# Building the gate matrices of a product-key expert layer: one second-key matrix of four on ScalarE, products written to PSUM with tokens interleaved

## The chip, the cores and the metric

One core of a Trainium2 chip runs the whole program, in fp32. The metric is the device time of one execution in microseconds (us). Differences are judged between medians of repeated runs.

## What is computed

An encoder block for 1024 tokens of width 1024: two attention branches, gating and an output projection, then a product-key expert layer (16384 experts of one neuron each, 8 heads, 16 experts per head) and a last RMS norm. Only the expert layer matters here. For each token it finds 128 pairs of a head's first and second key (i1, i2, each 0 to 127) with a softmax gate each, and computes

```python
e_idx = i1 * PEER_NKEYS + i2
...
a = jnp.einsum('cd,chkd->chk', xk, u)
w = gk * jax.nn.gelu(a, approximate=False)
...
return jnp.einsum('chk,chkd->cd', w, vv)
```

where u and vv are rows of two tables of 16384 x 1024, taken at e_idx.

## The kernel before

The eight tiles of 128 tokens are treated in two ways. Tiles 0 to 4 are "slotted": GpSimd gathers single rows of both tables (L1611), VectorE forms the dot product (L1530) and adds the weighted row (L1545). There are 640 such slots, and they are spread over the other stages. Tiles 5 to 7 (384 tokens) are "dense": every expert is computed for every token, block by block (128 blocks of 128 experts), and the result is multiplied by a gate matrix that is zero at the experts which a token did not choose. So the dense part has two stages.

**The build stage** makes that gate matrix: for each of the 384 tokens a 128 x 128 matrix, indexed by second key (partition) and first key (column). It runs in 96 batches (NBATCH) of 4 tokens (TB). Per batch:

- VectorE, `dense()` from L1500: one tensor_tensor makes the four first-key matrices e1 (L1510: 1 where the column number equals i1, the 128 slots of the token on the partitions), and four tensor_scalar, one for each token, make the second-key matrices e2 (L1513: the gate where the column number equals i2). e1 and e2 have two buffers each, so batch q waits for the products of batch q - 2 (`wait_full(dve, ("gm", q - 2))`). The fourth tensor_scalar counts up s_e.
- TensorE, `gate_matrix(q)`, L920: four matmuls e2.T @ e1 of 128 x 128 into one PSUM bank, 512 columns, one token after the other. Each fp32 matmul is two records in the trace, so a batch is 8 records. It waits for the bank (six rotate) and for s_e.
- ScalarE, `dense()`, L1162: one copy of the bank into a staging buffer. The staging buffer is ordered by first key and then token (16 tokens, SUB), so consecutive elements that the copy writes lie 16 elements, 64 bytes, apart.
- SP, L632: after each 4 batches a store of a staging buffer (1 MB, three of them rotate) to g_scratch in DRAM.

**The block stage** follows: TensorE computes the scores of a block (L929), ScalarE its GELU (L1169), VectorE multiplies by the gates of that block (L1523), which two big loads bring back from g_scratch (L623), and TensorE multiplies by the value rows (L937). TensorE starts it when all 96 copies are done (`wait_free(pe, *LAST_GM)`).

How many expert slots come after each step is a plan that `schedule()` works out from costs written by hand (`dense_steps()`); the change leaves those costs as they are, so the slots stay after the same batches.

The tables iota (column numbers) and idxT hold what the comparisons need: idxT[:, tt, 0 / 1 / 2, t] is the first key, the second key and the gate of token t of dense tile tt, with the slot on the partition.

Of the kernel before, what the change touches and what calls it, by code (L numbers as in the profile page):

```python
# [20 lines left out]
ALU = mybir.AluOpType  # L21
ACT = mybir.ActivationFunctionType
AX = mybir.AxisListType.X

P = 128
# [9 lines left out]
DENSE = SIZES[-1]  # L35
# [4 lines left out]
TB = 4  # L40
NBATCH = DT // TB
SUB = 16
# [165 lines left out]
def encoder_kernel(nc, x, g_mix, b_gate, q_norm_g, k_norm_g, rel_bias, sink, g_ffn, peer_u, peer_v, g_final,  # L208
# [19 lines left out]
    with ExitStack() as ctx:  # L228
        def sb(name, shape, dt=F32):
            return ctx.enter_context(nc.sbuf_tensor(name, shape, dt))  # L230

        def sem(name):
            return ctx.enter_context(nc.semaphore(name))
# [7 lines left out]
        arena = sb("arena", [P, 7168])  # L241
# [8 lines left out]
        iota = sb("iota", [P, P])  # L250
# [21 lines left out]
        bias = arena[:, 4096:7168].rearrange("p (h n) -> p h n", h=NH)  # L272
# [42 lines left out]
        gfin = sb("gfin", [P, D])  # L315
        wide = gwide[:, :, :, :].rearrange("p a k n -> p (a k n)")
        idxT = arena[:, 4096:4096 + 384 * DENSE].rearrange("p (t c n) -> p t c n", t=DENSE, c=3)
        e1 = arena[:, 2048:3072].rearrange("p (b t n) -> p b t n", b=2, t=TB)
        e2 = arena[:, 3072:4096].rearrange("p (b t n) -> p b t n", b=2, t=TB)
        staged = [kv[:, 0:2048], kv[:, 2048:4096], wide[:, 0:2048]]  # L320
# [58 lines left out]
        s_yr = sem("s_yr")  # L379
        s_gfin = sem("s_gfin")  # L380
        s_e = sem("s_e")
        s_gw = [sem(f"s_gw{i}") for i in range(3)]
        s_gc = [sem(f"s_gc{i}") for i in range(2)]
        s_blk = [sem(f"s_blk{i}") for i in range(NRING)]
# [36 lines left out]
        def bank(key):  # L421
            return ps[:, BANKS[SLOT[key][0]], :]

        def wait_full(eng, key):
            b, u = SLOT[key]
            eng.wait_ge(s_full[b], u + 1)

        def freed(ins, key):
            return ins.then_inc(s_free[SLOT[key][0]], 1)
# [24 lines left out]
        def wait_free(eng, *ks):  # L454
            for b in range(NBK):
                uses = [SLOT[k][1] for k in ks if SLOT[k][0] == b]
                if uses:
                    eng.wait_ge(s_free[b], max(uses) + 1)
# [224 lines left out]
        def _(pe):  # L683
            def claim(key):
                b, u = SLOT[key]
                if u:
                    pe.wait_ge(s_free[b], u)
                return bank(key)

            def full(ins, key):  # L690
                ins.then_inc(s_full[SLOT[key][0]], 1)
# [6 lines left out]
            o = claim(("vec",))  # L698
            full(pe.transpose(o[:, 0:24], vrow[:], ident[0:24, 0:24]), ("vec",))
            pe.wait_ge(s_rbb, 1)  # L700
            for h in range(NH):
                o = claim(("line", h))
# [211 lines left out]
            def gate_matrix(q):  # L914
                if q == 0:
                    wait_free(pe, *[("gt", tt) for tt in range(DENSE)])
                o = claim(("gm", q))
                pe.wait_ge(s_e, q + 1)
                for k in range(TB):
                    ins = pe.matmul(o[:, k * P:(k + 1) * P], e2[:, q % 2, k, :], e1[:, q % 2, k, :], start=True, stop=True)  # L920
                full(ins, ("gm", q))

            def scores_of_block(b):
# [17 lines left out]
            def dense():  # L941
                for q in range(NBATCH):
                    gate_matrix(q)
                    yield
                wait_free(pe, *LAST_GM)
                for b in range(NB + 2):
                    if b < NB:
                        scores_of_block(b)
                    if b >= 2:
                        rows_of_block(b - 2)  # L950
                    yield
# [9 lines left out]
        def _(act):  # L961
# [26 lines left out]
            for p in range(NT + 2):  # L988
                if 1 <= p <= NT:
                    q, T = p - 1, ORDER[p - 1]  # L990
                    key = ("kv", q)
                    wait_full(act, key)
                    o = bank(key)
# [4 lines left out]
                if p >= 2:  # L998
                    q, T = p - 2, ORDER[p - 2]
# [152 lines left out]
                    yield from stage(g)  # L1152

            def dense():
                for q in range(NBATCH):
                    u, r = divmod(q, SUB // TB)
                    key = ("gm", q)
                    wait_full(act, key)
                    if r == 0 and u >= 3:
                        act.wait_ge(s_gw[u % 3], 16 * (u // 3))  # L1160
                    dst = staged[u % 3].rearrange("p (i t) -> p t i", t=SUB)[:, r * TB:(r + 1) * TB, :]
                    freed(act.copy(dst, bank(key).rearrange("p (t i) -> p t i", t=TB)), key)  # L1162
                    yield
                for b in range(NB + 2):
                    if b < NB:
                        act.wait_ge(s_at, b + 1)
                        if b >= 3:
                            act.wait_ge(s_dv, b - 2)
                        act.activation(pw[b % 3], ps[:, 4 + b % 2, 0:DT], ACT.Gelu).then_inc(s_gl, 1)  # L1169
                    yield  # L1170
# [26 lines left out]
            for g in range(GROUPS):  # L1197
                merge(g, front(g), slots)
            merge(GROUPS, dense(), slots)
            for _ in slots:  # L1200
                pass
# [5 lines left out]
        def _(dve):  # L1207
# [64 lines left out]
            for p in range(NT + 1):  # L1272
# [4 lines left out]
                if 1 <= p <= NT:  # L1277
                    q = p - 1
# [221 lines left out]
            def dense():  # L1500
                for tt in range(DENSE):
                    key = ("gt", tt)
                    wait_full(dve, key)
                    freed(dve.tensor_copy(idxT[:, tt, :, :], bank(key)[:, 0:3 * P].rearrange("p (c n) -> p c n", c=3)), key)
                wait_free(dve, *[("gt", tt) for tt in range(DENSE)])
                for q in range(NBATCH):
                    tt, t0 = divmod(q * TB, P)
                    if q >= 2:
                        wait_full(dve, ("gm", q - 2))
                    dve.tensor_tensor(e1[:, q % 2, :, :], iota[:].unsqueeze(1).to_broadcast([P, TB, P]),  # L1510
                                      idxT[:, tt, 0, t0:t0 + TB].unsqueeze(2).to_broadcast([P, TB, P]), ALU.is_equal)
                    for k in range(TB):
                        ins = dve.tensor_scalar(e2[:, q % 2, k, :], iota[:], idxT[:, tt, 1, t0 + k:t0 + k + 1], idxT[:, tt, 2, t0 + k:t0 + k + 1],  # L1513
                                                ALU.is_equal, ALU.mult)
                    ins.then_inc(s_e, 1)
                    yield
                for b in range(NB + 2):
                    if 1 <= b <= NB:
                        c = (b - 1) // RB
                        dve.wait_ge(s_gl, b)  # L1520
                        dve.wait_ge(s_gc[c % 2], 16 * (c // 2 + 1))
                        p3 = pw[(b - 1) % 3].rearrange("p (u n) -> p u n", u=NSUB)
                        dve.tensor_tensor(p3, p3, gchunk[c % 2][:, :, (b - 1) % RB, :], ALU.mult).then_inc(s_pm, 1)  # L1523
                    yield
# [64 lines left out]
            for g in range(GROUPS):  # L1589
                merge(g, front(g), slots)  # L1590
            merge(GROUPS, dense(), slots)
            for _ in slots:
                pass
# [75 lines left out]
```

## Time and profile before

| what | value |
|---|---|
| median of 3 runs | 3513.6 us (3512.6 to 3515.96) |
| time of the profiled execution | 3505.45 us |
| its span, first to last instruction | 3503.3 us |
| build stage, first e1 to the issue of the last store | 1886.4 to 2072.3 us |
| mean granted TensorE clock over the span | 0.909 of 2.4 GHz |

Engines are named PE (TensorE), PEld (its weight loads), DVE (VectorE), ACT (ScalarE), POOL (GpSimd) and SP (the queue that issues DMAs). A row of a timeline gives start, duration, engine, line, operation, out<-in, shape, and in brackets how long the engine had been idle and what ended it; "x4" merges four instructions. Instructions of one engine that follow without a wait overlap a little, so the cost of one more is the distance of the starts, not its duration.

### The profile page before, as it was taken

What the parts mean: (1) busy time and instruction counts of PE and PEld (TensorE: products, weight loads), DVE (VectorE), ACT (ScalarE), POOL (GpSimd) and SP (SyncE); (2) the same over time, 40 slices, a digit from 0 to 9 for tenths busy, and PEclk for the clock granted to TensorE, in tenths of its full rate; (3) what the DMA queues carried; (4) which work ended last, traced back from release to release, by engine and by line L of the source; (5) the groups of instructions that cost most, each with busy time, mean ns of one, the idle gap of its engine ahead of it and who ended that gap; (6) DMA issues with size and microseconds to landing.
All of it is one profiled execution on the core that took longest, in us unless ns stands there. A gap on an engine that the chain in (4) does not pass through costs nothing.

```text
span 3503.3 us, 34423 instructions
## 1 busy us (share of the span) xinstructions
PE 2882.6 (82%) x11282; PEld 1902.2 (54%) x11282; DVE 2503.4 (71%) x5152; ACT 621.7 (18%) x1181; POOL 1436.5 (41%) x1284
## 2 busy tenths in 40 slices
PE   7877888867877859895833669989899999899993
PEld 6776666755666637554522555545454555454551
DVE  3317776799866898887899977756566666666667
ACT  2311531123411125310102530000000000000000
POOL 0000445214552145576111116645465555555654
PEclk9988899888998969997866889999999999999997
DMA  5245779846797458799433469999999999999996
GB/s 180 88 186 180 253 242 388 307 168 207 265 408 289 157 205 281 252 412 412 161 115 107 183 236 405 407 370 354 376 401 393 380 393 355 366 393 385 372 369 229
DMA packets 290189, 1018.66 MB, mean 291 GB/s; under 512 B 28963, under 2 KB 69179, under 8 KB 271836
## 3 DMA queue, kind: packets, MB, share of 16 engines
q0 software_dynamic: 184320, 671.17, 51.3%
q1 hardware_dynamic: 105692, 345.30, 26.3%
q8 instruction: 91, 1.49, 0.2%
q14 instruction: 86, 0.70, 0.1%
HBM read 978.60 MB, written 37.75 MB: 290 GB/s over the span
## 4 chain that ended last, share of the span: by engine, by line
PE 39%; DVE 13%; DMA 7%; issue 3%; SPq 1%; POOL 1%; ACT 1%; DVEq 0%; POOLq 0%; ACTq 0%
PE ps L929 17%; PE ps L937 17%; DMA vbuf<-in_peer_v_dram,idx 2%; DMA wbuf<-in_peer_v_dram 2%; DVE arena L1513 2%; DVE hcur L1545 2%; DVE arena L1510 1%; PE ps L810 1%; DVE ubuf L1530 1%; DMA kv<-in_peer_v_dram 1%; SPq L612 1%; PE ps L778 1%; PE ps L920 1%; PE ps L847 1%; PE ps L795 1%
## 5 line engine op out<-in xcount | busy, mean ns | idle before, releaser
L1611 POOL DMA_INDIRECT ubuf<-in_peer_u_dram,idx x640 | 771.2, 1205 | 1723.5 <-DVE a L1530 1216.3
L1545 DVE SCALAR_TENSOR_TENSOR hcur<-vbuf,w,hcur 128x1024 f32<-128x1024 f32 x640 | 823.5, 1287 | 54.6 <-DMA vbuf<-in_peer_v_dram,idx 52.4
L1530 DVE CUSTOM_DVE_ANT_0 ubuf<-ubuf,xn 128x1024 f32<-128x1024 f32 x640 | 779.7, 1219 | 30.2 <-DMA ubuf<-in_peer_u_dram,idx 29.2
L1611 POOL DMA_INDIRECT vbuf<-in_peer_v_dram,idx x640 | 665.1, 1039 | 316.2 <-issue 189.2
L929 PE MATMUL ps<-qxT,wbuf 128*128 128x384 f32 x1376 | 463.6, 491 | 28.6 <-DMA wbuf<-in_peer_v_dram 27.3
L929 PEld LDWEIGHTS ps<-qxT,wbuf 128*128 128x128 f32 x1376 | 263.8, 192 | 232.8 <-issue 44.5
L937 PE MATMUL ps<-wbuf,arena 128*128 128x512 f32 x780 | 347.8, 596 | 7.7 <-DVE arena L1523 7.7
L888 PE MATMUL ps<-qxT,wbuf 128*128 128x256 f32 (+2 forms) x1024 | 246.5, 398 | 18.7 <-DMA gwide<-in_skt_dram 18.0
L937 PEld LDWEIGHTS ps<-wbuf,arena 128*128 128x128 f32 x780 | 149.1, 191 | 182.8 <-issue 158.0
L847 PE MATMUL ps<-gwide,wbuf 128*128 128x256 f32 (+2 forms) x1024 | 245.6, 396 | 2.7 <-ACT oT L1066 2.7
L929 PE MATMUL ps<-qxT,kv 128*128 128x384 f32 x672 | 225.4, 489 | 10.7 <-DMA kv<-in_peer_v_dram 10.7
L888 PEld LDWEIGHTS ps<-qxT,wbuf 128*128 128x128 f32 x1024 | 182.7, 202 | 66.1 <-DMA gwide<-in_skt_dram 20.1
L847 PEld LDWEIGHTS ps<-gwide,wbuf 128*128 128x128 f32 x1024 | 185.8, 202 | 54.8 <-ACT oT L1066 4.3
L1169 ACT ACTIVATE arena<-ps 128x384 f32<-128x384 f32 x86 | 42.1, 490 | 855.5 <-PE ps L929 855.5
L778 PE MATMUL ps<-kv,qxT 128*128 128x512 f32 x256 | 146.8, 706 | 54.0 <-ACT arena L1043 41.0
L929 PEld LDWEIGHTS ps<-qxT,kv 128*128 128x128 f32 x672 | 128.3, 191 | 110.2 <-issue 20.6
L810 PE MATMUL ps<-kv,arena 128*128 128x64 f32 x1376 | 178.1, 280 | 2.3 <-ACT arena L1061 2.3
L810 PEld LDWEIGHTS ps<-kv,arena 128*128 128x128 f32 x1376 | 174.2, 202 | 2.9 <-ACT arena L1061 2.9
L920 PE MATMUL ps<-arena 128*128 128x128 f32 x768 | 123.0, 314 | 63.4 <-DVE arena L1513 63.4
L864 PE MATMUL ps<-wbuf,gwide 128*128 128x256 f32 x512 | 122.0, 403 | 60.1 <-DMA wbuf<-in_wpk_dram 39.6
L920 PEld LDWEIGHTS ps<-arena 128*128 128x128 f32 x768 | 109.0, 221 | 77.7 <-issue 77.7
L853 PE MATMUL ps<-oT,wbuf 128*128 128x256 f32 (+2 forms) x512 | 128.0, 395 | 26.4 <-DMA wbuf<-in_wpk_dram 26.4
(200 smaller groups left out, 3280.1 us busy)
## 6 DMA issues: line engine op xcount, KB each, us to landing
wbuf<-in_wpk_dram SPq DMA_DIRECT2D x114, 1024.0 KB, 6.6
wbuf<-in_ut_dram SPq DMA_DIRECT2D x86, 512.0 KB, 6.9
wbuf<-in_peer_v_dram SPq DMA_DIRECT2D x86, 512.0 KB, 9.4
kv<-in_ut_dram SPq DMA_DIRECT2D x42, 512.0 KB, 6.8
kv<-in_peer_v_dram SPq DMA_DIRECT2D x42, 512.0 KB, 9.3
g_scratch<-kv SPq DMA_DIRECT2D x16, 1024.0 KB, 3.8
gwide<-g_scratch SPq DMA_DIRECT2D x4, 3072.0 KB, 41.4
arena<-g_scratch SPq DMA_DIRECT2D x4, 3072.0 KB, 38.2
```

What stands on the lines that cost most here:

```text
L778: ins = pe.matmul(ps[:, 6 * (a % 2) + b, :], q, kaT[:, b * 512:(b + 1) * 512], start=True, stop=True)
L810: ins = pe.matmul(ps[:, 4 + tile % 2, (n % NH) * HD:(n % NH + 1) * HD], pt[:, (b - lo) * P:(b - lo + 1) * P], vab[:, b, kind * P + half * ...
L847: ins = pe.matmul(o[:, 0:n * P], w[:, k, cols], nT[:, k, 0:n * P], start=k == 0, stop=k == DK - 1)
L853: ins = pe.matmul(o[:, 0:n * P], w[:, 4 * br + k, cols], oT[:, 4 * br + k, 0:n * P], start=k == 0, stop=k == 3)
L864: ins = pe.matmul(o[:, 0:WC], mixT[:, k, tt * P:(tt + 1) * P], w[:, k, :], start=k == 0, stop=k == DK - 1)
L888: ins = pe.matmul(o[:, 0:n * P], w[:, k, (i % 2) * P:(i % 2 + 1) * P], qxT[:, k, 0:n * P], start=k == 0, stop=k == DK - 1)
L920: ins = pe.matmul(o[:, k * P:(k + 1) * P], e2[:, q % 2, k, :], e1[:, q % 2, k, :], start=True, stop=True)
L929: ins = pe.matmul(ps[:, 4 + b % 2, 0:DT], w[:, k, :], qxT[:, k, 0:DT], start=k == 0, stop=k == DK - 1)
L937: ins = pe.matmul(ps[:, DBANK[tt] + j, :], pw[b % 3][:, tt * P:(tt + 1) * P], v[:, j * 512:(j + 1) * 512], start=b == 0, stop=b == NB - 1)
L1530: dve.tensor_tensor_reduce(ubuf[n % NU][:], ubuf[n % NU][:], xn[:, b, :], 1.0, 0.0, ALU.mult, ALU.add, a16[:, n // TOPK % 2, k:k + 1]).the ...
L1545: dve.scalar_tensor_tensor(out=h, in0=vbuf[n % NV][:], scalar=w16[:, n // TOPK % 2, n % TOPK:n % TOPK + 1], in1=h, op0=ALU.mult, op1=ALU.a ...
L1611: pool.indirect_dma_start(rows[n % ring][:], None, table[:, :], bass.IndirectOffsetOnAxis(indices[:, n:n + 1], 0)).then_inc(landed[n % rin ...
```

## The change

For three of the four tokens of a batch nothing changes in how e2 is made. For the fourth, ScalarE makes it in two activations: away = |i2 - column|, and then Relu(gate - gate * away), which is the gate where the distance is 0 and 0 elsewhere, as gates are positive and distances whole numbers. VectorE makes minus the gates once, ahead of the stage (`minus`). TensorE waits for a new semaphore, s_e_last, next to s_e. ScalarE makes away three batches ahead and the matrix two batches ahead, between the wait for the products of batch q and the copy of batch q.

The four matmuls of a batch write their 128 columns four elements (16 bytes) apart, so that a bank holds, for each first key, the four tokens side by side. The copy then reads the bank in order and writes runs of four elements (16 bytes) that are 64 bytes apart. What the staging buffer holds is the same as before.

```diff
--- before.py
+++ after.py
@@ -315,6 +315,8 @@
         gfin = sb("gfin", [P, D])
         wide = gwide[:, :, :, :].rearrange("p a k n -> p (a k n)")
         idxT = arena[:, 4096:4096 + 384 * DENSE].rearrange("p (t c n) -> p t c n", t=DENSE, c=3)
+        minus = arena[:, 5248:5248 + 128 * DENSE].rearrange("p (t n) -> p t n", t=DENSE)
+        away = arena[:, 5632:5888].rearrange("p (b n) -> p b n", b=2)
         e1 = arena[:, 2048:3072].rearrange("p (b t n) -> p b t n", b=2, t=TB)
         e2 = arena[:, 3072:4096].rearrange("p (b t n) -> p b t n", b=2, t=TB)
         staged = [kv[:, 0:2048], kv[:, 2048:4096], wide[:, 0:2048]]
@@ -379,6 +381,9 @@
         s_yr = sem("s_yr")
         s_gfin = sem("s_gfin")
         s_e = sem("s_e")
+        s_idxT = sem("s_idxT")
+        s_away = sem("s_away")
+        s_e_last = sem("s_e_last")
         s_gw = [sem(f"s_gw{i}") for i in range(3)]
         s_gc = [sem(f"s_gc{i}") for i in range(2)]
         s_blk = [sem(f"s_blk{i}") for i in range(NRING)]
@@ -916,8 +921,9 @@
                     wait_free(pe, *[("gt", tt) for tt in range(DENSE)])
                 o = claim(("gm", q))
                 pe.wait_ge(s_e, q + 1)
+                pe.wait_ge(s_e_last, q + 1)
                 for k in range(TB):
-                    ins = pe.matmul(o[:, k * P:(k + 1) * P], e2[:, q % 2, k, :], e1[:, q % 2, k, :], start=True, stop=True)
+                    ins = pe.matmul(o.rearrange("p (i t) -> p t i", t=TB)[:, k, :], e2[:, q % 2, k, :], e1[:, q % 2, k, :], start=True, stop=True)
                 full(ins, ("gm", q))
 
             def scores_of_block(b):
@@ -1152,14 +1158,39 @@
                     yield from stage(g)
 
             def dense():
+                def column(q):
+                    return divmod(q * TB + TB - 1, P)
+
+                def distance(q):
+                    tt, t = column(q)
+                    if q >= 2:
+                        act.wait_ge(s_e_last, q - 1)
+                    act.activation(away[:, q % 2, :], iota[:], ACT.Abs, scale=-1.0, bias=idxT[:, tt, 1, t:t + 1]).then_inc(s_away, 1)
+
+                def last_of(q):
+                    tt, t = column(q)
+                    act.wait_ge(s_away, q + 1)
+                    act.activation(e2[:, q % 2, TB - 1, :], away[:, q % 2, :], ACT.Relu, scale=minus[:, tt, t:t + 1],
+                                   bias=idxT[:, tt, 2, t:t + 1]).then_inc(s_e_last, 1)
+
+                act.wait_ge(s_idxT, 1)
+                distance(0)
+                distance(1)
+                last_of(0)
+                last_of(1)
+                distance(2)
                 for q in range(NBATCH):
                     u, r = divmod(q, SUB // TB)
                     key = ("gm", q)
                     wait_full(act, key)
+                    if q + 2 < NBATCH:
+                        last_of(q + 2)
+                    if q + 3 < NBATCH:
+                        distance(q + 3)
                     if r == 0 and u >= 3:
                         act.wait_ge(s_gw[u % 3], 16 * (u // 3))
-                    dst = staged[u % 3].rearrange("p (i t) -> p t i", t=SUB)[:, r * TB:(r + 1) * TB, :]
-                    freed(act.copy(dst, bank(key).rearrange("p (t i) -> p t i", t=TB)), key)
+                    dst = staged[u % 3].rearrange("p (i t) -> p i t", t=SUB)[:, :, r * TB:(r + 1) * TB]
+                    freed(act.copy(dst, bank(key).rearrange("p (i t) -> p i t", t=TB)), key)
                     yield
                 for b in range(NB + 2):
                     if b < NB:
@@ -1503,13 +1534,14 @@
                     wait_full(dve, key)
                     freed(dve.tensor_copy(idxT[:, tt, :, :], bank(key)[:, 0:3 * P].rearrange("p (c n) -> p c n", c=3)), key)
                 wait_free(dve, *[("gt", tt) for tt in range(DENSE)])
+                dve.tensor_scalar(minus, idxT[:, :, 2, :], -1.0, None, ALU.mult).then_inc(s_idxT, 1)
                 for q in range(NBATCH):
                     tt, t0 = divmod(q * TB, P)
                     if q >= 2:
                         wait_full(dve, ("gm", q - 2))
                     dve.tensor_tensor(e1[:, q % 2, :, :], iota[:].unsqueeze(1).to_broadcast([P, TB, P]),
                                       idxT[:, tt, 0, t0:t0 + TB].unsqueeze(2).to_broadcast([P, TB, P]), ALU.is_equal)
-                    for k in range(TB):
+                    for k in range(TB - 1):
                         ins = dve.tensor_scalar(e2[:, q % 2, k, :], iota[:], idxT[:, tt, 1, t0 + k:t0 + k + 1], idxT[:, tt, 2, t0 + k:t0 + k + 1],
                                                 ALU.is_equal, ALU.mult)
                     ins.then_inc(s_e, 1)
```

## Rows read from the trace of the kernel before

**Rows 1.** The page: busy time of the engines, and the chain that ended last, by line.
```profile
PE 2882.6 (82%) x11282; PEld 1902.2 (54%) x11282; DVE 2503.4 (71%) x5152; ACT 621.7 (18%) x1181; POOL 1436.5 (41%) x1284
...
PE ps L929 17%; PE ps L937 17%; DMA vbuf<-in_peer_v_dram,idx 2%; DMA wbuf<-in_peer_v_dram 2%; DVE arena L1513 2%; DVE hcur L1545 2%; DVE arena L1510 1%; PE ps L810 1%; DVE ubuf L1530 1%; DMA kv<-in_peer_v_dram 1%; SPq L612 1%; PE ps L778 1%; PE ps L920 1%; PE ps L847 1%; PE ps L795 1%
```

**Rows 2.** Busy time of each engine in three stretches (span; PE, PEld, DVE, ACT, POOL).
```profile
1886.40:2072.20 185.80, 123.04 (x768) 108.97 (x768) 178.91 (x509) 101.68 (x98) 18.04 (x17) 0.88 0.47 179
2072.20:2100.00 27.80, 19.80 (x53) 10.88 (x54) 9.44 (x14) 1.52 (x4) 8.46 (x8) 0.83 1.00 351
2100.00:3480.00 1380.00, 1311.76 (x3532) 673.97 (x3530) 911.76 (x1204) 71.27 (x157) 790.94 (x699) 0.98 0.98 376
```

**Rows 3.** Groups of instructions in the build stage (busy, mean ns, idle before, releaser).
```profile
L920 PE MATMUL ps<-arena 128*128 128x128 f32 x768 | 123.0, 314 | 63.4 <-DVE arena L1513 63.4
...
L1513 DVE TENSOR_SCALAR arena<-iota,arena 128x128 f32<-128x128 f32 x384 | 106.2, 337 | 0.0
L1162 ACT COPY kv<-ps 128x512 f32<-128x512 f32 x64 | 66.7, 1047 | 68.6 <-PE ps L920 68.6
L1510 DVE TENSOR_TENSOR arena<-iota,arena 128x512 f32<-128x512 f32 x96 | 65.5, 683 | 7.0 <-PE ps L920 6.8
...
L1545 DVE SCALAR_TENSOR_TENSOR hcur<-vbuf,w,hcur 128x1024 f32<-128x1024 f32 x9 | 11.5, 1276 | 0.0
```

**Rows 4.** Timeline of two batches of the build stage, TensorE at full clock.
```profile
1908.14 0.68 DVE L1510 TENSOR_TENSOR arena<-iota,arena 128x512 f32<-128x512 f32 x1
...
1908.75 1.11 DVE L1513 TENSOR_SCALAR arena<-iota,arena 128x128 f32<-128x128 f32 x4
...
1909.77 0.68 DVE L1510 TENSOR_TENSOR arena<-iota,arena 128x512 f32<-128x512 f32 x1
1909.97 0.97 PEld L920 LDWEIGHTS ps<-arena 128*128 128x128 f32 x8 [0.66 <-issue]
1910.00 1.13 PE L920 MATMUL ps<-arena 128*128 128x128 f32 x8 [0.50 <-DVE arena L1513]
...
1911.17 1.04 ACT L1162 COPY gwide<-ps 128x512 f32<-128x512 f32 x1 [0.59 <-PE ps L920]
```

**Rows 5.** Timeline of the build stage around an expert slot and after it.
```profile
1961.41 1.21 DVE L1530 CUSTOM_DVE_ANT_0 ubuf<-ubuf,xn 128x1024 f32<-128x1024 f32 x1
...
1963.75 0.68 DVE L1510 TENSOR_TENSOR arena<-iota,arena 128x512 f32<-128x512 f32 x1
...
1965.61 3.76 PE L920 MATMUL ps<-arena 128*128 128x128 f32 x16 [2.84 <-DVE arena L1513]
...
1967.69 0.69 DVE L1510 TENSOR_TENSOR arena<-iota,arena 128x512 f32<-128x512 f32 x1 [0.61 <-PE ps L920]
...
1969.56 2.87 PE L920 MATMUL ps<-arena 128*128 128x128 f32 x16 [0.20 <-DVE arena L1513]
```

**Rows 6.** The chain that ended last, in order of time (start, us, what).
```profile
1888.31 2.06 PE ps L920 x8
...
2057.95 2.06 PE ps L920 x8
...
2071.20 1.06 ACT gwide L1162
...
2077.40 17.81 DMA gwide<-g_scratch
```

**Rows 7.** Groups of ScalarE's instructions over the whole span.
```profile
L1123 ACT COPY qxT<-ps 128x512 f32<-128x512 f32 x16 | 9.3, 584 | 12.5 <-PE ps L876 12.4
...
L1096 ACT ACTIVATE arena<-ps,vcol 128x128 f32<-128x128 f32 x16 | 5.9, 367 | 48.3 <-PE ps L847 48.3
...
L1148 ACT ACTIVATE arena<-arena 128x128 f32<-128x128 f32 x8 | 2.5, 309 | 157.8 <-DVE arena L1466 157.8
```

**Rows 8.** Timeline of ScalarE: two instructions that follow without a wait.
```profile
62.23 0.28 ACT L981 COPY arena<-ps 128x128 f32<-128x128 f32 x1
62.38 0.31 ACT L982 ACTIVATE arena<-ps 128x128 f32<-128x128 f32 x1
```

## The prediction

> **What bounds the kernel now.** The page comes first. TensorE is busy for 82% of the span, and lines 929 and 937 hold 34% of the chain that ended last; lines 1510, 1513 and 920, the build stage, hold some 4% [rows 1]. As a share of busy time is an average over stages, I then read the stretches. In the 185.8 us of the build stage VectorE is busy for 178.9, TensorE for 123.0 and ScalarE for 101.7 us. From 2100 us on TensorE is busy for 1311.8 of 1380 us [rows 2]. So VectorE sets the build stage, and TensorE all that follows. As the block stage starts only when the gate matrices are done, a microsecond taken from the build stage comes off the end.
>
> The groups of the stage give its make-up: 96 tensor_tensor (0.683 us), 384 tensor_scalar (0.337 us), 9 pairs of expert instructions. VectorE waited for TensorE for 6.8 us in all, TensorE for VectorE for 63.4 us, and ScalarE for TensorE [rows 3]. Two views of the timeline show a batch. With TensorE at its full 2.4 GHz, VectorE goes from one tensor_tensor to the next in 1.63 us: 0.61 to the first tensor_scalar and 1.02 for the four, 0.255 each. The last ends at 1909.86, TensorE works from 1910.00 to 1911.13, and ScalarE's copy starts at 1911.17: from VectorE's end to full products are 1.31 us. VectorE may begin batch q + 2 only then, and has 0.23 us to spare (1911.17 against 1911.40, one period of 1.63 after 1909.77) [rows 4]. After an expert slot (2.34 us on VectorE) TensorE has been idle for 2.84 us, and two batches take 3.76 us instead of about 2.3; this is the lower clock of 1.2 GHz (granted 0.88 over the stage, rows 2), and VectorE then waits 0.61 us [rows 5]. The chain in order of time has 12 such batches of 2.06 us or close to it (first and last shown), in which TensorE and not VectorE is on the path [rows 6].
>
> **The change part by part.**
>
> *VectorE makes three matrices instead of four.* 96 x 0.255 = 24.5 us less [rows 4], 1.375 us for a batch. Not all of it is kept:
> - In the 12 cold batches the path runs through TensorE, so 12 x 0.255 = 3.1 us are not earned. With VectorE faster, more of the cold batches come on the path: in the episode shown the one between 1967.69 and 1969.56 caused no wait, and would. One or two more for each of eight slots are 2 to 4 us. I take 5 us for both, between 3.1 and 7.
> - In the warm batches the loop over two buffers comes close: VectorE's new batch takes 1.72 - 0.255 = 1.465 us from start to the last matrix, the products 1.31, together 2.775 us for two batches, or 1.388 against VectorE's 1.375. TensorE's added wait on s_e_last stands behind the wait on s_e, in front of its weight loads, and all later batches are queued behind it. No row shows a wait that is already met; between nothing and the whole 0.14 us that TensorE now takes to start [rows 4] I take 0.04, as most of that is the signal itself. That makes 1.408 us, so 0.033 x 76 = 2.5 us lost (1 to 6).
>
> *minus*, one tensor_scalar of 384 columns before the stage: between the 0.337 us for 128 and the 0.683 us for 512 [rows 3], taken as 0.45 us. The first activations wait for it, but the first batch needs them only after a tensor_tensor and three tensor_scalar.
>
> *ScalarE's two activations.* An activation of 128 columns without operands per partition takes 0.309 us, with one such bias 0.367 us [rows 7]. So the distance (bias) costs about 0.37, and Relu (bias and scale) 0.43; at the least 0.31, at the most 0.5 each. They lie beside VectorE's work if ScalarE keeps up. Queued behind them on ScalarE is the copy of batch q, which frees the bank for TensorE five batches later and lets SP store; neither is near. The matrix for batch q + 2 is ready about 0.5 us after batch q, when VectorE still needs 0.9.
>
> *The copy* now takes 1.047 us for 512 columns [rows 3]; a copy of 512 columns from PSUM to long runs takes 0.584 [rows 7]. Reading and computing are alike, so the 64-byte steps of the writing are what costs. Runs of four elements lie between: 0.584 to 1.047. I take 0.65, nearer to the first, as three of four steps are then to the neighbour. The Trainium skill ("SBUF — State Buffer", Specifications) says that SBUF has lines of 16 bytes, and that two hits in a line are needed for the full rate; by that it would be the 0.584, and nothing in the sum changes, as no run here shows runs of four. ScalarE's batch is then 0.43 + 0.37 + 0.65 = 1.45 us of durations; following instructions start 0.13 us before the one ahead ends (0.28 against 0.15) [rows 8], so two overlaps leave 1.19. That is under VectorE's 1.41, with 0.22 to spare. The last copy is on the path [rows 6], and it gets shorter by 0.4 us.
>
> *The strided products* are the one cost with no row near it: all matmuls here write columns side by side. Eight weight loads take 0.97 us, the last about 0.19, so a pass of 128 columns goes on every 0.111 us, 267 cycles at 2.4 GHz for 128 columns [rows 4]. TensorE thus delivers one column in two of its cycles, not in one. From below the price is nothing (a gain is excluded, as the same columns are written); from above I take twice the time, 0.222 us a pass, what the half clock makes of it [rows 5]. I take nothing, since at half the column rate a write has two cycles. The Trainium skill says otherwise ("PSUM — Partial Sum Buffer", Specifications): lines of 8 bytes, and any pattern that is not contiguous slows matmuls significantly; by that the sum would be near the first rival's.
>
> *Sum:* -24.5 + 5 + 2.5 + 0.45 - 0.4 = -17 us. Stores, gate loads, block loads and expert slots stay the same and move up with the stage; the gate load of 17.8 us after it [rows 6] starts earlier by as much. Against the profiled execution of 3505.45 us (span 3503.3 and 2.15 around it) this is 3488.5. The median of the runs shown lies 8.15 us higher, so I forecast 3513.6 - 17 = 3496.6 us, and from 3492 to 3505 by the bounds above (at best 3.1 + 1 + 0.3 lost and 0.4 won, -20.5; at worst 7 + 6 + 0.7 lost, -10.8, and 2 us more where ScalarE comes late).
>
> **The rivals.**
> - *Strided writes stretch the matmuls* (slower). If a pass takes 0.222 us, the products take 1.31 + 8 x 0.111 = 2.20 us, and each batch goes as the cold ones go now: (1.465 + 2.20) / 2 = 1.83 us, against (185.8 - 8 x 2.34) / 96 = 1.74 now [rows 2, 5]. 96 x 0.09 = 9 us more, 3522 us. It decides from about 1.74 x 2 - 1.465 = 2.0 us for the products, 0.2 us a pass, 1.8 times. For it: nothing hides it, and TensorE's spare time is 0.5 us a batch [rows 4]. Against it: the two cycles a column. This is the rule of "PSUM — Partial Sum Buffer" in the Trainium skill. A pass stretched by a third gives 1.54 us for the batch and a gain of some 5 to 9 us.
> - *The copy does not get shorter* (the change does half of what it says). If runs of four cost like single elements, ScalarE needs 0.43 + 0.37 + 1.047 - 0.26 = 1.59 us a batch, and 1.85 if nothing overlaps. The expert slots, in which it is idle, let it catch up at 1.59; at 1.85 it sets the pace: 96 x 1.85 = 178 us and the pauses it can't use, no change, about 3511 us. For it: ScalarE's margin is only 0.22 us. Against it: the contiguous copy at 0.584.
>
> **How the numbers follow.** About 0.2% (7 us) is what a measurement of this kernel can tell from no change. The forecast has 0.62, the strided writes at nearly double 0.21, a partial stretch 0.07 (half of it a gain over 7 us), the long copy 0.10 (most of it within 7 us). So faster 0.66, same 0.13, slower 0.21. The range goes from 3489, the best case less the 3.4 us by which the runs shown differ, to 3524, which takes in the doubled pass; beyond lies a pass that also doubles at the low clock. The likeliest case alone has 3492 to 3505.
>
> **What would show it.** In the profile after: the build stage at about 169 us instead of 185.8; line 1513's group with 288 instructions at 0.337; TensorE's batch of eight still at 1.13 us when warm (2 us or more: the first rival); the copy near 0.6 (1.05: the second); VectorE waiting for TensorE in many more batches than 12, each for little; ScalarE's idle time before the two activations still put down to TensorE. The forecast is wrong if the stretch of eight matmuls grows past 1.6 us, if ScalarE has no idle time left, or if the block stage, 1380 us from 2100 on, does not simply move up.

## The result, and the profile after

| kernel | median of 6 runs | runs |
|---|---|---|
| before | 3514.81 us | 3512.6 to 3529.23 |
| changed | 3490.52 us | 3485.5 to 3495.92 |

The ratio is 0.9926 with a 95% interval of 0.9906 to 0.9945: 24.3 us less by the medians, where 17 were forecast. A second measurement of the same two kernels, on another occasion, gave 3495.21 us (6 runs) against 3515.57 us (11 runs) and a ratio of 0.9949 (0.9929 to 0.9969). A single run thus tells little, and most of what follows is read from the build stage in the trace, which repeats within 1 us: 185.9 us before, 162.0 and 162.6 us in two profiles of the changed kernel (the second profile is of the second measurement).

The page of the changed kernel (busy time of the engines; chain that ended last, by line), beside [rows 1]:

```profile
PE 2882.5 (83%) x11282; PEld 1901.0 (55%) x11282; DVE 2479.4 (71%) x5057; ACT 641.3 (18%) x1373; POOL 1433.8 (41%) x1284
...
PE ps L935 17%; PE ps L943 17%; PE ps L926 3%; DMA wbuf<-in_peer_v_dram 2%; DMA vbuf<-in_peer_v_dram,idx 2%; DVE hcur L1577 2%; PE ps L815 1%; SPq L617 1%; DMA kv<-in_peer_v_dram 1%; PE ps L783 1%; DVE ubuf L1562 1%; PE ps L852 1%; PE ps L800 1%; PE ps L893 1%; DMA gwide<-g_scratch 0%
```

Line 926 (920 before) is the products. The chain gives them 3%, where before they and the two lines of VectorE had 4% together. This is a change of book-keeping: what ended TensorE's waits is now shown as "issue" rather than as VectorE, as the wait for VectorE is no longer the last one before the instruction.

The build stage and what follows, beside [rows 2] (span; PE, PEld, DVE, ACT, POOL; then granted clock, DMA share, GB/s):

```profile
1886.35:2048.34 161.99, 120.70 (x768) 106.80 (x768) 154.26 (x413) 121.70 (x290) 18.22 (x17) 0.90 0.54 205
...
2076.00:3460.00 1384.00, 1315.81 (x3532) 675.74 (x3531) 910.14 (x1202) 71.29 (x157) 789.24 (x699) 0.98 0.98 375
```

The stage is 23.9 us shorter (23.3 with the second profile). VectorE is busy for 154.3 of 162.0 us (178.9 of 185.8 before), so it still sets the stage; TensorE is busy for 120.7, ScalarE for 121.7. The granted clock is 0.90, 0.88 before. The stage of the second profile, in which TensorE is busy for 121.3 us:

```profile
1882.90:2045.50 162.60, 121.28 (x768) 107.53 (x768) 154.29 (x413) 121.70 (x290) 18.27 (x17) 0.89 0.54 204
```

What follows the stage takes 1436.8 us to the end of the span, 1431.0 before, so that of the 23.9 us 18.2 arrive at the end of these two profiles. It need not be a cost of the change: the two profiles below whose VectorE makes all four matrices with two buffers and 8 slots, as before, have 1437.6 us (interleaved products alone) and 1437.3 us (the run with extra matmuls).

The groups of the stage, beside [rows 3]:

```profile
L926 PE MATMUL ps<-arena 128*128 128x128 f32 x768 | 120.7, 311 | 42.8 <-issue 38.6 <-ACT arena L1173 3.9
...
L1545 DVE TENSOR_SCALAR arena<-iota,arena 128x128 f32<-128x128 f32 x288 | 81.8, 339 | 0.0
L1542 DVE TENSOR_TENSOR arena<-iota,arena 128x512 f32<-128x512 f32 x96 | 65.6, 684 | 7.7 <-PE ps L926 7.5
L1173 ACT ACTIVATE arena<-arena 128x128 f32<-128x128 f32 x96 | 47.2, 493 | 38.9 <-PE ps L926 32.8
L1168 ACT ACTIVATE arena<-iota,arena 128x128 f32<-128x128 f32 x96 | 37.0, 386 | 4.2 <-DVE arena L1537 4.2
L1193 ACT COPY kv<-ps 128x512 f32<-128x512 f32 x64 | 36.0, 562 | 0.0
```

96 tensor_scalar are gone. The strided products take 0.311 us in the mean (0.314 before). Relu with two operands per partition takes 0.493 us, the distance with one 0.386 us, and the copy 0.562 us in place of 1.047. VectorE's waits for TensorE are 7.5 us (6.8 before).

A warm batch in the timeline, beside [rows 4]:

```profile
1908.38 0.85 DVE L1545 TENSOR_SCALAR arena<-iota,arena 128x128 f32<-128x128 f32 x3
...
1909.13 0.50 ACT L1173 ACTIVATE arena<-arena 128x128 f32<-128x128 f32 x1
1909.14 0.69 DVE L1542 TENSOR_TENSOR arena<-iota,arena 128x512 f32<-128x512 f32 x1
...
1909.33 1.13 PE L926 MATMUL ps<-arena 128*128 128x128 f32 x8 [0.24 <-issue]
1909.53 0.39 ACT L1168 ACTIVATE arena<-iota,arena 128x128 f32<-128x128 f32 x1
1909.75 0.85 DVE L1545 TENSOR_SCALAR arena<-iota,arena 128x128 f32<-128x128 f32 x3
1909.82 0.56 ACT L1193 COPY gwide<-ps 128x512 f32<-128x512 f32 x1
...
1910.50 0.49 ACT L1173 ACTIVATE arena<-arena 128x128 f32<-128x128 f32 x1
1910.52 0.69 DVE L1542 TENSOR_TENSOR arena<-iota,arena 128x512 f32<-128x512 f32 x1
```

VectorE's period is 1.38 us here (1909.14 to 1910.52) and 1.37 in the mean of the six from 1906.40 on; it never waits. Its last matrix ends at 1909.23 and TensorE starts at 1909.33, 0.10 us later; before, it was 0.14. The eight records take 1.13 us, as with side-by-side writes. ScalarE works from 1909.13 to 1910.38 and begins again at 1910.50, so 0.12 us a batch are left to it.

Around an expert slot, beside [rows 5]:

```profile
1914.63 1.22 DVE L1562 CUSTOM_DVE_ANT_0 ubuf<-ubuf,xn 128x1024 f32<-128x1024 f32 x1
...
1916.97 0.68 DVE L1542 TENSOR_TENSOR arena<-iota,arena 128x512 f32<-128x512 f32 x1
...
1918.53 1.13 PE L926 MATMUL ps<-arena 128*128 128x128 f32 x8 [2.58 <-issue]
...
1919.90 4.66 PE L926 MATMUL ps<-arena 128*128 128x128 f32 x24 [0.24 <-issue]
...
1921.64 0.69 DVE L1542 TENSOR_TENSOR arena<-iota,arena 128x512 f32<-128x512 f32 x1 [0.47 <-PE ps L926]
```

TensorE pauses for 2.58 us (2.84 before), and the first batch after the pause still takes 1.13 us. The low clock comes only with the next ones (three batches in 4.66 us). This is so after 5 of the 8 slots in this profile, and after 2 of 8 in the second profile of the same kernel; after the others the first batch runs at the low clock, all or part of it. The kernel before has it too, after 2 of its 8 slots; [rows 5] show one of the other six. One of the two:

```profile
1922.11 1.13 PE L920 MATMUL ps<-arena 128*128 128x128 f32 x8 [2.84 <-DVE arena L1513]
...
1923.73 3.56 PE L920 MATMUL ps<-arena 128*128 128x128 f32 x16 [0.50 <-DVE arena L1513]
```

### The profile page after: what moved, and what is told of

Read it like the earlier page. It is cut to its first block, busy times and chain, and to the rows that moved or that the text cites. A ratio compares the mean times of both kernels' runs of the same rounds, so it can differ in the third digit from the quotient of the medians.

```text
span 3485.1 us, 34594 instructions
## 1 busy us (share of the span) xinstructions
PE 2882.5 (83%) x11282; PEld 1901.0 (55%) x11282; DVE 2479.4 (71%) x5057; ACT 641.3 (18%) x1373; POOL 1433.8 (41%) x1284
## 4 chain that ended last, share of the span: by engine, by line
PE 42%; DVE 9%; DMA 7%; issue 4%; SPq 1%; ACT 1%; POOL 1%; DVEq 0%; POOLq 0%; ACTq 0%
PE ps L935 17%; PE ps L943 17%; PE ps L926 3%; DMA wbuf<-in_peer_v_dram 2%; DMA vbuf<-in_peer_v_dram,idx 2%; DVE hcur L1577 2%; PE ps L815 1%; SPq L617 1%; DMA kv<-in_peer_v_dram 1%; PE ps L783 1%; DVE ubuf L1562 1%; PE ps L852 1%; PE ps L800 1%; PE ps L893 1%; DMA gwide<-g_scratch 0%
## 5 line engine op out<-in xcount | busy, mean ns | idle before, releaser
L852 PEld LDWEIGHTS ps<-gwide,wbuf 128*128 128x128 f32 x1024 | 185.9, 202 | 54.7 <-ACT oT L1072 4.3
L926 PE MATMUL ps<-arena 128*128 128x128 f32 x768 | 120.7, 311 | 42.8 <-issue 38.6
L869 PEld LDWEIGHTS ps<-wbuf,gwide 128*128 128x128 f32 x512 | 102.9, 202 | 75.7 <-DMA wbuf<-in_wpk_dram 37.7
```

The source lines that it names most:

```text
L852: ins = pe.matmul(o[:, 0:n * P], w[:, k, cols], nT[:, k, 0:n * P], start=k == 0, stop=k == DK - 1)
L869: ins = pe.matmul(o[:, 0:WC], mixT[:, k, tt * P:(tt + 1) * P], w[:, k, :], start=k == 0, stop=k == DK - 1)
L926: ins = pe.matmul(o.rearrange("p (i t) -> p t i", t=TB)[:, k, :], e2[:, q % 2, k, :], e1[:, q % 2, k, :], start=True, stop=True)
```

## The experiments

The stage below is always from VectorE's first comparison to the issue of the last store.

### One half: the interleaved products and the short copy alone

The kernel before, with

```diff
-                    ins = pe.matmul(o[:, k * P:(k + 1) * P], e2[:, q % 2, k, :], ...
+                    ins = pe.matmul(o.rearrange("p (i t) -> p t i", t=TB)[:, k, :], e2[:, q % 2, k, :], ...
```

and the copy of the change.

> VectorE makes all four second-key matrices again; the products are still written with tokens interleaved and the copy is the short one. My theory (strided products cost nothing here, and VectorE's instructions set the build stage): eight records of the products still take 1.13 us when warm, the copy 0.56 us, VectorE's batch 1.63 us as before, the build stage 185 to 186 us, and the time within 3 us of the kernel before. Rival (the short copy itself brings part of the gain): a stage of 175 to 182 us, 5 us or more faster. Rival (strided products are slow and the change hid it): eight records above 1.13 us and a stage longer than 186 us.

The stage of this kernel (span; busy time of PE, PEld, DVE, ACT, POOL):

```profile
1895.70:2081.00 185.30, 122.48 (x768) 108.39 (x768) 178.56 (x508) 57.77 (x98) 17.67 (x17) 0.88 0.47 179
```

The instructions of its lines 1162 and 920, the copy and the products (durations in ns, minimum, median and maximum; first and last start):

```profile
L1162 ACT COPY kv<-ps x64: 586/586/587, 1899.7 to 2073.8; 128x512 f32<-128x512 f32 x64
...
L920 PE MATMUL ps<-arena x768: 274/275/553, 1897.6 to 2080.0; 128*128 128x128 f32 x192
```

The copy takes 0.586 us, the products 0.275 us for a record as before, the stage 185.3 us. The ratio to the kernel before is 0.9998 (0.9983 to 1.0013). So the strided writes and the shorter copy together do not change the time, while VectorE makes all four matrices: it sets the stage.

### The other half: ScalarE's matrix alone

The changed kernel with the products side by side and the long copy.

> ScalarE makes the fourth matrix, but the products are written token after token and the copy is the long one (1.047 us). My theory: ScalarE then needs 0.49 + 0.39 + 1.05 less about 0.3 of overlap, some 1.62 us a batch, and becomes the bound between the expert slots; the slots let it catch up a part, so the build stage takes 164 to 172 us against 162.0 with both halves, and the time is 14 to 22 us under the kernel before. Rival (the two halves are independent, the interleaving is worth nothing): 162 us again, with VectorE's batch at 1.37 us. Rival (no overlap on ScalarE): 1.93 us a batch and a stage over 185 us, no gain.

The stage of this kernel, and then two of its copies in the timeline:

```profile
1888.40:2051.60 163.20, 121.42 (x768) 107.70 (x768) 154.80 (x414) 149.16 (x290) 18.73 (x17) 0.89 0.54 203
```

```profile
1928.94 1.03 ACT L1193 COPY gwide<-ps 128x512 f32<-128x512 f32 x1
...
1930.42 1.04 ACT L1193 COPY gwide<-ps 128x512 f32<-128x512 f32 x1
```

163.2 us, 1.2 more than with both halves, and a ratio of 0.9925 (0.990 to 0.995): this half has all the gain that can be measured. It is a little less than my theory expected, as ScalarE's batch is 1.48 us (from copy to copy, 1928.94 to 1930.42) and not 1.62. That is still more than VectorE's 1.37, but ScalarE catches up in the expert slots, of which there are 8 in 96 batches. The interleaving buys room on ScalarE, which this stage hardly needs.

### What the pauses cost: both kernels without expert slots in the stage

In the plan of both kernels:

```diff
     out[-1][-1] += total - done
+    out[-1][NBATCH] += sum(out[-1][:NBATCH])
+    out[-1][:NBATCH] = [0] * NBATCH
```

> The kernel before with the 8 expert slots of the build stage moved behind it, so that TensorE has no pause in the stage. The stage alone is read, from the first comparison of VectorE to the issue of the last store. My theory (VectorE alone sets it, 1.63 us a batch): 185.9 less 8 x 2.34 and less the waits after the slots (about 6) = 161 us, with TensorE at full clock after the first batches. Rival (waits for TensorE come elsewhere): over 164 us.

> The changed kernel with the same 8 slots moved. My theory (a warm batch loses nothing to the loop over two buffers): 1.37 us a batch, a stage of 136 to 138 us, 24 to 25 us under the same of the kernel before. As forecast (0.033 us lost in each warm batch): 1.40 us a batch and 21 to 22 us under it. If the pauses after the slots cost the changed kernel more than the kernel before, the difference here is larger than the 23.9 us with slots, by as much.

The stage of the kernel before, and then of the changed kernel, both without slots:

```profile
1885.50:2045.10 159.60, 109.99 (x768) 94.56 (x768) 158.96 (x484) 100.52 (x97) 0.54 (x1) 0.98 0.37 152
```

```profile
1883.90:2019.00 135.10, 109.96 (x768) 94.63 (x768) 133.89 (x388) 120.55 (x289) 0.06 (x1) 0.98 0.44 180
```

159.6 and 135.1 us, a difference of 24.5 us. That is 96 x 0.255 with nothing lost in the warm batches, and so against the 21 to 22 us of the forecast. (Two small terms cancel in it: the last copy is 0.5 us shorter, and at the start of the stage, while TensorE's clock is still low, VectorE waits for 1.2 us instead of 0.6.) With slots the difference is 23.9 us, or 23.3 with the second profile, so the pauses after the slots cost the changed kernel 0.6 to 1.2 us more than they cost the kernel before.

### TensorE's two waits in the other order

```diff
-                pe.wait_ge(s_e, q + 1)
                 pe.wait_ge(s_e_last, q + 1)
+                pe.wait_ge(s_e, q + 1)
```

> The changed kernel with TensorE's two waits in the other order, so that the one for VectorE comes last. Theory (the order decides when TensorE starts): it starts 0.14 us after VectorE's last matrix as in the kernel before, not 0.10, the warm batch takes 1.38 to 1.40 us in place of 1.37, and the build stage 1 to 2 us more than 162.0. Rival (a wait that is already met costs nothing in either place): 0.10 us, 1.37 us, 162 us.

The timeline of three warm batches of this kernel:

```profile
1925.26 0.85 DVE L1545 TENSOR_SCALAR arena<-iota,arena 128x128 f32<-128x128 f32 x3
...
1926.03 0.68 DVE L1542 TENSOR_TENSOR arena<-iota,arena 128x512 f32<-128x512 f32 x1
...
1926.26 1.13 PE L926 MATMUL ps<-arena 128*128 128x128 f32 x8 [0.27 <-DVE arena L1545]
...
1927.42 0.69 DVE L1542 TENSOR_TENSOR arena<-iota,arena 128x512 f32<-128x512 f32 x1
...
1928.80 0.69 DVE L1542 TENSOR_TENSOR arena<-iota,arena 128x512 f32<-128x512 f32 x1
...
1930.20 0.69 DVE L1542 TENSOR_TENSOR arena<-iota,arena 128x512 f32<-128x512 f32 x1
```

TensorE now starts 0.15 us after the last matrix (1926.11 to 1926.26), and its wait is again put down to VectorE. VectorE's period is 1.39 us (three in 1926.03 to 1930.20). The stage takes 163.3 us, 1.3 more than the first profile of the changed kernel and 0.7 more than the second. The order decides when TensorE starts, as the theory had it; in total time it can't be told (0.9956, 0.994 to 0.9971).

### The strided writes by themselves

The kernel before with extra matmuls of 512 columns to a spare bank, whose products are not used:

```diff
+                for _ in range(8):
+                    pe.matmul(s2, ident[:], m32, start=True, stop=True)
+                for _ in range(8):
+                    pe.matmul(apart, ident[:], m32, start=True, stop=True)
+                for _ in range(12):
+                    pe.matmul(s2, w16, m16, start=True, stop=True)
+                for _ in range(12):
+                    pe.matmul(apart, w16, m16, start=True, stop=True)
```

s2 writes the columns side by side, apart four elements from each other; m32 is fp32, m16 bf16. Eight more of the first kind go ahead, so that the clock is up.

> The kernel before with extra matmuls of 512 columns into a spare PSUM bank, in TensorE's idle time before the build stage: fp32 side by side (to warm, then again), fp32 with the four-element step, bf16 side by side, bf16 with the four-element step. Their products are not used. Rival (steps cost in fp32 too, and 128 columns are too few to show it): fp32 with the step well above 0.43 us. Rival (steps never cost): bf16 the same with and without.

The durations of the four lines in this order (ns; the first and the last start in us):

```profile
L878 PE MATMUL ps<-iota,ident x16: 592/593/593, 1803.1 to 1809.6; 128*128 128x512 f32 x16
...
L880 PE MATMUL ps<-iota,ident x16: 592/592/592, 1810.0 to 1816.5; 128*128 128x512 f32 x16
...
L882 PE MATMUL ps<-ident x12: 379/379/379, 1816.9 to 1819.3; 128*128 128x512 bf16 x12
...
L884 PE MATMUL ps<-ident x12: 592/634/634, 1819.5 to 1824.1; 128*128 128x512 bf16 x12
```

In fp32 sixteen records start within 6.5 us either way, 0.43 us each, and a record takes 0.592 us with and without the step. In bf16 twelve start within 2.4 us side by side, 0.22 us each, and within 4.6 us with the step (1819.5 to 1824.1), 0.42 us each: 1.9 times. The granted clock is 1.00 in all four, so 0.43 us for 512 columns is a column in two cycles of 2.4 GHz, and 0.22 us a column in one. So the step costs nothing where a column comes every two cycles, and where one comes every cycle it brings the time to that of a column every two (0.42 us). This fits the reason that the prediction gave; that it is the rate of the columns, and not something else in which the two types differ, was not tested apart.

### A third buffer

Both kinds of key matrices get a third buffer, so that VectorE waits for batch q - 3; in the changed kernel, and in the kernel before:

```diff
-                    if q >= 2:
-                        wait_full(dve, ("gm", q - 2))
+                    if q >= 3:
+                        wait_full(dve, ("gm", q - 3))
```

with e1 and e2 at q % 3 (the third in columns 0 to 1023 of the arena, which are free in this stage).

> The changed kernel with three buffers for both kinds of key matrices in place of two, so that VectorE waits for the products of batch q - 3. Theory (VectorE's waits of 7.5 us after the slots are for want of a buffer): they go nearly all, the stage takes 155 to 157 us, and the time is 5 to 7 us under the changed kernel. Rival (TensorE at the lower clock needs 1.8 us a batch and falls behind by more than one buffer): 3 us or less.

> The kernel before with three buffers for both kinds of key matrices. Theory (VectorE's waits after the slots are all for want of a buffer): its 6.8 us of waits go, the stage takes 177 to 179.5 us in place of 185.9. With both kernels free of such waits, the difference between them is what the fourth matrix costs VectorE, 24.5 us, and the short last copy: 178 less 152.5 is 25. Rival (the waits only move to another place): 183 us or more.

The stage of the changed kernel with three buffers, and then of the kernel before with three:

```profile
1893.90:2046.40 152.50, 115.67 (x768) 104.03 (x768) 152.50 (x413) 118.66 (x290) 18.25 (x17) 0.90 0.58 218
```

```profile
1886.70:2064.30 177.60, 119.71 (x768) 107.15 (x768) 177.60 (x509) 101.20 (x98) 18.17 (x17) 0.89 0.50 187
```

152.5 and 177.6 us; VectorE is busy without a gap in both, and no wait for TensorE is left in either. The waits cost the changed kernel 9.5 us, more than the theory's 5 to 7, and the kernel before 8.3, both somewhat more than the 7.5 and 6.8 us that VectorE is shown as waiting. Without them the two differ by 25.1 us, 24.5 for the matrices and some 0.5 for the last copy. So of the 25.1 the waits for TensorE at its low clock took 1.2 us back in the changed kernel (1.6 by the second pair of profiles, 162.6 and 152.7), where 5 were forecast. Some 0.6 of it falls at the start of the stage, as the runs without slots show. The kernel before with three buffers ran once (3508.0 us), so for it only the stage is read.

To see whether the shorter stage reaches the end, the changed kernel and the one with three buffers ran side by side:

> The changed kernel once more, to stand beside the next one on the same chip: a ratio of 0.991 to 0.995 to the kernel before, a build stage of 162 us.

> The changed kernel with three buffers once more, beside the changed kernel itself. Theory (the 9.5 us which the stage got shorter come off the end): 7 to 10 us under the changed kernel, a ratio of about 0.990 to the kernel before. Rival (they are lost again behind the stage): the same as the changed kernel within 3 us.

3495.21 us (0.9949, 0.9929 to 0.9969) and 3487.78 us (0.992, 0.9901 to 0.994); on the other occasion three buffers gave 0.991 (0.9889 to 0.9932). The medians differ by 7.4 us, the stage by 9.9 (162.6 against 152.7), and the intervals overlap, so the size is not settled by the totals. The two profiled executions do not show it (3489.7 us with three buffers, 3486.2 without; the stage began 10.8 us later in the former). By the medians this is the fastest version of the study: 28 to 30 us under the kernel before.

### A longer pause

```diff
                         add_row(t, n, t % 2)
+                        if 0 <= m - sum(map(sum, SLOTS[:GROUPS - 1])) < sum(SLOTS[-1][:NBATCH]):
+                            dve.tensor_scalar(arena[:, 1024:1152], iota[:], 1.0, None, ALU.mult)
```

> The changed kernel with one more tensor_scalar of 128 columns on VectorE after each of the 8 expert slots of the build stage, so that TensorE's pause there is about 2.8 us, as in the kernel before, in place of 2.58. Theory (the shorter pause is why TensorE's clock stays low for a shorter time in the changed kernel): the first batch after a slot runs at 1.2 GHz in all 8, some stretches at the low clock last 7 us again, VectorE's waits grow from 7.5 to 10 us or more, and the stage takes 166 us or more, of which 2 are the added instructions. Rival (the pause's length has nothing to do with it): waits of 7 to 8 us and a stage of about 164 us.

The stage of this kernel, and then one slot in its timeline, with the added instruction and TensorE's first batch after it:

```profile
1885.20:2049.70 164.50, 122.27 (x768) 108.55 (x768) 155.29 (x421) 121.65 (x290) 17.55 (x17) 0.88 0.53 202
```

```profile
1915.64 0.22 DVE L1612 TENSOR_SCALAR arena<-iota 128x128 f32<-128x128 f32 x1
1915.78 0.68 DVE L1542 TENSOR_TENSOR arena<-iota,arena 128x512 f32<-128x512 f32 x1
...
1917.33 1.13 PE L926 MATMUL ps<-arena 128*128 128x128 f32 x8 [2.72 <-issue]
```

The instruction delayed VectorE by only 0.14 us, so the pause became 2.72 and not 2.84 us. The waits grew to 9.2 us in 18 places, the granted clock fell to 0.88, and the stage took 164.5 us, of which 8 x 0.14 = 1.1 are the instructions. The first batch after a slot is at the low clock (all or part of it) in 7 of 8 places, the one shown being the exception, but it is so in 3 and in 6 of 8 in the two profiles of the changed kernel and in 6 of 8 in the kernel before. So the forecast that a pause as long as before brings the low clock in all 8 rested on a wrong picture of the kernel before, and the count of such places does not follow the length of the pause. What does go with it are the long stretches at the low clock, in which the products take over 2 us longer in all than at the full clock: two here (6.87 us from 1994.21 and 6.70 us from 2015.03, four batches each), none and one in the two profiles of the changed kernel, three in the kernel before. TensorE's busy time goes the same way: 120.7 and 121.3 us at 2.58 us of pause, 122.3 at 2.72, 123.0 in the kernel before at 2.84. That is the way of the theory, but with one profile at 2.72 us, and a difference of 0.6 us between two of the unchanged kernel, I call it inconclusive.

## Why the prediction was right, and where it was wrong

**Right: the bound and the main term.** VectorE set the stage, and one matrix less in four is worth 96 x 0.255 = 24.5 us: this is the difference without slots (159.6 less 135.1). What the stage gained came off the end within what the totals can tell: 24.3 us by the medians, 18 to 20 on the second occasion.

**Right: the strided products cost nothing, and the extra matmuls fit the reason given.** The batch of eight stayed at 1.13 us. Of the rule of the Trainium skill ("PSUM — Partial Sum Buffer", Specifications (TRN2)), that patterns that are not contiguous slow matmuls significantly, the runs show the part that concerns bf16 (0.22 to 0.42 us); the fp32 matmuls of this kernel are not slowed, and there the measurement decides. The first rival is out.

**Right: ScalarE keeps up**, though with less to spare than the 0.22 us of the forecast: 0.12. Relu was 0.493 us (0.43 taken, 0.5 the upper bound), the distance 0.386 (0.37), the copy 0.562 (0.65). That the three add up to 1.44 us, with 1.45 forecast, is luck: Relu's error and the copy's cancel. They overlap less than was taken, so ScalarE works 1.25 us a batch and not 1.19. The copy came out at the lower bound, the 0.584 us of a copy to long runs. "SBUF — State Buffer" of the Trainium skill (Specifications (TRN2)), with lines of 16 bytes and the full rate from two hits in a line on, would put it there, and the trace agrees. The second rival is out twice: the copy did get shorter, and with the long copy the stage is still 163.2 us.

**Wrong: two losses were put far too high**, which makes the sum 17 instead of 24. The median of 3490.5 us lies under the likeliest case (3492 to 3505) and, as a bare number, just inside the whole range (3489 to 3524). Measured against the kernel before, the time came out just below the lower end of the range (0.7% less there, 0.74% measured). By the prediction's own terms that end would lie a microsecond higher, as its best case of -20.5 us gives 3493 and not 3492.
- *The cold batches: 5 us taken, 3.1 the lower bound, 1.2 measured* (25.1 us of difference with three buffers, 23.9 with two; 1.6 by the second profiles). The step that failed is "In the 12 cold batches the path runs through TensorE, so 12 x 0.255 = 3.1 us are not earned", with 2 us for more of them to come. It took the time that TensorE spends at the low clock in the kernel before as given. In the changed kernel TensorE spends less there: its products are busy for 120.7 us (121.3 in the second profile) and not 123.0, while without slots both kernels have 110.0. If this is taken off the 3.1 us, the rest comes near the time by which VectorE's waits grew over the 6.8 us of the kernel before:

| kernel | products busy, us | less than before | 3.1 less that | VectorE's waits grew by |
|---|---|---|---|---|
| changed | 120.7 | 2.3 | 0.7 | 0.7 |
| changed, second profile | 121.3 | 1.8 | 1.3 | 1.3 |
| ScalarE's matrix alone | 121.4 | 1.6 | 1.4 | 1.3 |
| two waits in the other order | 120.7 | 2.3 | 0.8 | 1.1 |
| longer pause | 122.3 | 0.8 | 2.3 | 2.4 |

So, as far as five single profiles can show it, the 3.1 us fit, but what TensorE gained was left out, and the further 2 us did not come. VectorE waits in 15 places instead of 12, for 0.2 to 0.8 us after a slot (0.5 to 0.6 before). TensorE spends less time at the low clock because the long stretches are fewer: after three slots of the kernel before (one is in [rows 5]) the products take some 2.6 us longer than at the full clock and after the other five 1.3 to 1.7, and in the changed kernel all eight take 1.4 to 1.7, or seven in the second profile. Why they are fewer stays open. That the shorter pause does it is what I think; the run with the longer pause did not settle it.
- *The warm batches: 2.5 us taken, 1 the lower bound, nothing measured* (1.37 us a batch, no wait). The loop over two buffers was worked out rightly for a start 0.14 us after VectorE's end: the 1.388 us are what the swapped waits show (1.39). But the added wait did not lengthen this start; standing last, it shortened it to 0.10 us, and (1.465 + 1.27) / 2 = 1.368 us is then level with VectorE's own period, which is 1.37 us also with three buffers, where nothing holds it. The step that failed is the price of the added wait, 0.04 us: I had bounded it from below at nothing, and a gain was not excluded by any row.

The small terms held: *minus* costs 0.47 us (0.45 taken), the last copy gives back 0.48 (0.4). With the measured losses the sum is -24.5 + 1.2 + 0 + 0.47 - 0.48 = -23.3 us. (The stage as read here begins after *minus*, so its 23.9 us are to be held against -23.8.)

## What to carry to other kernels

Where a pause lets TensorE's clock fall, do not subtract a fixed number of cold batches from a gain: the time at the low clock moves with the change (here 13.0 us more than without pauses, and 10.7 or 11.3 after it), and not in the same way in each run of one kernel. A stage run once without the pauses and once with more buffers gives the two ends. Before a copy is made faster, look at whether its engine has room in the pauses of the engine that sets the pace; here the faster copy alone gave nothing. And when one engine waits on two semaphores for each step, try both orders: here TensorE started 0.05 us sooner, and a batch took 0.02 us less, with the first wait on the one that comes last in time.

## What the runs showed of the hardware that I had not expected

- Writing matmul results four fp32 elements apart in PSUM costs nothing for fp32 operands (0.43 us a record of 512 columns either way) and 1.9 times for bf16 (0.22 to 0.42 us).
- With two waits ahead of a matmul, TensorE starts 0.10 us after VectorE's last instruction if the wait for VectorE comes first, and 0.15 us after it if that wait comes last.
- After a pause of 2.58 us TensorE's first batch still ran at the full clock (1.13 us) in 5 of 8 places of one profile and in 2 of 8 of another of the same kernel, and after 2.84 us in 2 of 8 of the kernel before. The batches that followed were then at the low one.
